# Fourier mixer: channel frequencies 0 to 64 computed, the others mirrored

### Which function is being tuned?

```python
def fourier_mix(u, w_fourier):                 # u: (B, T=2048, 512), 4 groups of 128 channels
    ug = u.reshape(B, T, 4, 128)
    f = jnp.fft.fft2(ug, axes=(1, 3), norm="ortho").real
    return jnp.einsum('btgc,gcd->btgd', f, w_fourier).reshape(B, T, 512)
...
        attn_l = mla_attention(qn_l, qr_l, k_nope, k_rope, v_all)   # 8 heads, 2048 queries, 2304 keys
        four_l = fourier_mix(u_f, w_fourier[l])
        y_lat = jnp.concatenate([four_l, attn_l], axis=-1) @ w_out[l]
        x = x + gt_m * rms_norm(y_lat, g_post_mix[l])
        h2 = modulate(rms_norm(x, g_pre_ffn[l]), sh_f, sc_f)
        x = x + gt_f * rms_norm(swiglu(h2, w_gate[l], w_up[l], w_down[l]), g_post_ffn[l])
```

### What was edited?

The DFT of real channels is even or odd in the channel frequency. The change keeps 64 frequencies of each group (0 to 63) in a `pos` unit of 128 columns for two groups, frequency 64 of all four groups in a third unit of 4 columns, and gets frequencies 65 to 127 from the same pair of sums with the sign of one turned. The position table matmuls go from 64 to 40. The eviction of a `pos` pair writes four half rows in place of two. Frequency 64 is gathered in `s64` and moved by four DMAs into a row of `catT`. The layout of `catT` changes to two groups by 64 rows, so `keep_wfo` writes `w_out` in four quarters in place of one tile.

```diff
-    pos = [(("pos", n, part), 0) for n in range(8) for part in range(2)]
-    jobs += pos[:8] + [(("ada", 3), 85)] + pos[8:] + [(("mid",), 0)] + [(("wfo", i), 102) for i in range(8)]
+    pos = [(("pos", n, part), 0) for n in range(6) for part in range(2) if n % 3 < 2 or part == 0]
+    jobs += pos[:5] + [(("ada", 3), 85)] + pos[5:] + [(("mid",), 0)] + [(("wfo", i), 102) for i in range(8)]
...
-        return [0.216] * (5 if job[2] == 0 and job[1] < 4 else 4)
+        return [0.216] * (5 if job[2] == 0 and job[1] < 3 else 4)
...
-                    m = e.matmul(psum[:, b, g * 128:(g + 1) * 128], lhsT=UT[:, g, ci * 128:(ci + 1) * 128],
-                                 rhs=csc[:, 0:128] if ci < 8 else csc[:, 128:256], start=True, stop=True)
+                if ci < 8:
+                    m = e.matmul(psum[:, b, g * 65:(g + 1) * 65], lhsT=UT[:, g, ci * 128:(ci + 1) * 128], rhs=csc[:, 0:65], start=True, stop=True)
+                elif ci < 16:
+                    m = e.matmul(psum[:, b, g * 64:(g + 1) * 64], lhsT=UT[:, g, ci * 128:(ci + 1) * 128], rhs=csc[:, 128:192], start=True, stop=True)
...
         def position(n, part, c, b):
-            par, g = n // 4, n % 4
+            par, un = n // 3, n % 3
+            out = pb(b, 512, 0, 4) if un == 2 else pb(b)
...
-            return e.matmul(pb(b), lhsT=PQ[:, ci, g * 128:(g + 1) * 128], rhs=tabs[:, ci, :], start=c == 0, stop=c == 3 and (part == 1 or par == 1))
+            return e.matmul(out, lhsT=unit_of(un, ci), rhs=tabs[:, ci, :], start=c == 0, stop=c == 3 and (part == 1 or par == 1))
...
-            return e.matmul(pb(b), lhsT=wf[:, i // 2, :], rhs=wout[:, i // 2, (i % 2) * 512:(i % 2 + 1) * 512], start=True, stop=True)
+            for j in range(2):
+                g = i // 4 * 2 + j
+                m = e.matmul(psum[:, b, j * 256:(j + 1) * 256], lhsT=wf[:, g, :], rhs=wout[:, g, (i % 4) * 256:(i % 4 + 1) * 256], start=True, stop=True)
+            return m
...
         def keep_pq(ci, b):
-            if ci < 16:
-                e.tensor_copy(out=PQ[:, ci, :], in_=pb(b)).then_inc(v_side, 1)
+            groups = psum[:, b, 0:260].rearrange("p (g c) -> p g c", c=65)
+            if ci < 8:
+                e.tensor_copy(out=P64[:, ci, :], in_=groups[:, :, 64])
+                e.tensor_copy(out=PQ[:, ci, :].rearrange("p (g c) -> p g c", g=4), in_=groups[:, :, 0:64]).then_inc(v_side, 1)
+            elif ci < 16:
+                e.tensor_copy(out=PQ[:, ci, :], in_=pb(b, 256)).then_inc(v_side, 1)
...
         def combine(n, part, b):
...
-            e.tensor_tensor(out=catT[:, g, par:1024:2], in0=evenA[:], in1=pb(b), op=ALU.subtract).then_inc(v_half, 1)
-            if par == 0:
-                e.tensor_tensor(out=catT[:, g, 2046:1025:-2], in0=evenA[:, 1:512], in1=psum[:, b, 1:512], op=ALU.add).then_inc(v_side, 1)
-            else:
-                e.tensor_tensor(out=catT[:, g, 2047:1024:-2], in0=evenA[:], in1=pb(b), op=ALU.add).then_inc(v_side, 1)
+            e.tensor_tensor(out=catT[:, 2 * un, there], in0=evenA[:], in1=pb(b), op=ALU.subtract).then_inc(v_half, 1)
+            e.tensor_tensor(out=catT[:, 2 * un + 1, there], in0=evenA[:], in1=pb(b), op=ALU.add).then_inc(v_half, 1)
+            e.tensor_tensor(out=catT[:, 2 * un + 1, back], in0=evenA[:, m0:512], in1=psum[:, b, m0:512], op=ALU.subtract).then_inc(v_half, 1)
+            e.tensor_tensor(out=catT[:, 2 * un, back], in0=evenA[:, m0:512], in1=psum[:, b, m0:512], op=ALU.add).then_inc(v_side, 1)
+
...
+        def keep_wfo(i, b):
+            sl = slice((i % 4) * 256, (i % 4 + 1) * 256)
+            for j in range(2):
+                for half in range(2):
+                    e.tensor_copy(out=wout[j * 64:j * 64 + 64, i // 4 * 2 + half, sl], in_=psum[half * 64:half * 64 + 64, b, j * 256:(j + 1) * 256]).then_inc(v_side if j and half else v_half, 1)
...
-                i = job[1]
-                e.tensor_copy(out=wout[:, i // 2, (i % 2) * 512:(i % 2 + 1) * 512], in_=pb(b)).then_inc(v_side, 1)
+                keep_wfo(job[1], b)
...
-        e.wait_ge(p_side, JOB["mid",] + 1)
+        e.wait_ge(v_side, JOB["mid",] + 1)
+        for g in range(4):
+            e.dma_start(out=catT[g % 2 * 64:g % 2 * 64 + 1, g // 2 * 2 + 1, :], in_=s64[g:g + 1, :]).then_inc(l_s64, 16)
```

More of the change, by code:

```diff
@@ L255, in build @@
     alt_d = din("alt", [128, 512], BF16)
+    csz_d = din("csz", [128, 192], BF16)
     rope_d = din("rope", [4, 128, 2, 512])
@@ L298, in build @@
     QTl = [T("QT%d" % g, [128, 8, 512], BF16, R2 + g * 8 * KB) for g in range(4)]
-    PQ = T("PQ", [128, 16, 512], BF16, R5)
+    PQ = T("PQ", [128, 16, 256], BF16, R5)
+    P64 = T("P64", [128, 8, 4], BF16, R5 + 8 * KB)
+    csz = T("csz_s", [128, 192], BF16, R5 + 8 * KB + 64)
+    s64 = T("s64", [4, 2048], BF16, R5 + 9 * KB)
     catT = T("catT", [128, 8, S], BF16, R3)
@@ L448, in build @@
     l_gate = [sem("l_gate%d" % i) for i in range(2)]
-    l_tab, l_alt = sem("l_tab"), sem("l_alt")
+    l_tab, l_alt, l_s64 = sem("l_tab"), sem("l_alt"), sem("l_s64")
     l_p7x = [sem("l_p7x%d" % i) for i in range(4)]
@@ L697, in channels, with unit_of, row_of @@
             for g in range(4):
-                if ci < 16:
-                    m = e.matmul(psum[:, b, g * 128:(g + 1) * 128], lhsT=UT[:, g, ci * 128:(ci + 1) * 128],
-                                 rhs=csc[:, 0:128] if ci < 8 else csc[:, 128:256], start=True, stop=True)
+                if ci < 8:
+                    m = e.matmul(psum[:, b, g * 65:(g + 1) * 65], lhsT=UT[:, g, ci * 128:(ci + 1) * 128], rhs=csc[:, 0:65], start=True, stop=True)
+                elif ci < 16:
+                    m = e.matmul(psum[:, b, g * 64:(g + 1) * 64], lhsT=UT[:, g, ci * 128:(ci + 1) * 128], rhs=csc[:, 128:192], start=True, stop=True)
                 else:
-                    m = e.matmul(psum[0:1, b, g * 128:(g + 1) * 128], lhsT=u512[:, g:g + 1], rhs=csc[:, 0:128], start=True, stop=True)
+                    m = e.matmul(psum[0:1, b, g * 65:(g + 1) * 65], lhsT=u512[:, g:g + 1], rhs=csc[:, 0:65], start=True, stop=True)
             return m
+        def unit_of(un, ci):
+            return P64[:, ci, :] if un == 2 else PQ[:, ci, un * 128:(un + 1) * 128]
+        def row_of(un):
+            return prow[:, 256:260] if un == 2 else prow[:, un * 128:(un + 1) * 128]
         def position(n, part, c, b):
-            par, g = n // 4, n % 4
+            par, un = n // 3, n % 3
+            out = pb(b, 512, 0, 4) if un == 2 else pb(b)
             if n == 0 and part == 0 and c == 0:
@@ L711, in position @@
                 e.wait_ge(l_tab, 16)
-                e.wait_ge(l_alt, 16)
+                e.wait_ge(l_alt, 32)
             if c == 4:
-                if g == 0:
+                if n == 0:
                     e.wait_ge(v_bfo, 2)
                 for k in range(2):
-                    e.matmul(psum[:, b, 0:1], lhsT=csc[:, 0:128], rhs=bfo[:, k, g:g + 1], start=False, stop=False)
-                return e.matmul(pb(b), lhsT=prow[:, g * 128:(g + 1) * 128], rhs=altt[:], start=False, stop=True)
+                    if un == 2:
+                        e.matmul(psum[0:4, b, 0:1], lhsT=bfo[:, k, :], rhs=csc[:, 64:65], start=False, stop=False)
+                    else:
+                        for j in range(2):
+                            e.matmul(psum[:, b, 0:1], lhsT=csz[:, 64 - 64 * j:192 - 64 * j], rhs=bfo[:, k, 2 * un + j:2 * un + j + 1], start=False, stop=False)
+                return e.matmul(out, lhsT=row_of(un), rhs=altt[:], start=False, stop=True)
             ci = (part * 2 + par) * 4 + c
-            return e.matmul(pb(b), lhsT=PQ[:, ci, g * 128:(g + 1) * 128], rhs=tabs[:, ci, :], start=c == 0, stop=c == 3 and (part == 1 or par == 1))
+            return e.matmul(out, lhsT=unit_of(un, ci), rhs=tabs[:, ci, :], start=c == 0, stop=c == 3 and (part == 1 or par == 1))
         def centre(b):
-            for g in range(4):
+            for un in range(3):
+                out = psum[0:4 if un == 2 else 128, b, un:un + 1]
                 for c in range(4):
-                    e.matmul(psum[:, b, g:g + 1], lhsT=PQ[:, c, g * 128:(g + 1) * 128], rhs=altt[:, 0:1], start=c == 0, stop=False)
-                m = e.matmul(psum[:, b, g:g + 1], lhsT=prow[:, g * 128:(g + 1) * 128], rhs=altt[:, 0:1], start=False, stop=True)
+                    e.matmul(out, lhsT=unit_of(un, c), rhs=altt[:, 0:1], start=c == 0, stop=False)
+                m = e.matmul(out, lhsT=row_of(un), rhs=altt[:, 0:1], start=False, stop=True)
             return m
@@ L748, in project_out @@
                 e.wait_ge(v_side, JOB["wfo", 7] + 1)
+                e.wait_ge(l_s64, 64)
             if t % 4 == 0 and nh == 0 and ch == 0:
@@ L1130, in keep_pq @@
         def keep_pq(ci, b):
-            if ci < 16:
-                e.tensor_copy(out=PQ[:, ci, :], in_=pb(b)).then_inc(v_side, 1)
+            groups = psum[:, b, 0:260].rearrange("p (g c) -> p g c", c=65)
[4 more added lines that the diff above has]
```

(54 more changed lines are left out.)

### What does the profiler show before the change?

The page is one execution under the profiler, slowest core; times in us unless marked ns, Lnnn a source line. Parts: engine busy times, 40 slices in busy tenths (PEclk is TensorE's granted clock), DMA queues, the critical chain, the costliest instruction groups (busy, mean ns, idle before and its releaser), DMA issues.

```text
span 942.0 us, 17865 instructions; the slowest of 8 cores (935.8 to 942.0 us)
## 1 busy us (share of the span) xinstructions
PE 861.9 (92%) x6367; PEld 435.3 (46%) x6367; DVE 331.7 (35%) x558; ACT 445.1 (47%) x669; POOL 187.6 (20%) x206
## 2 busy tenths in 40 slices
PE   0668788989999999999989999999999999999997
PEld 0333343556555555555434444444444444444443
DVE  0226767954334455556342331111112221121112
ACT  3047755969999999999532111111112111111111
POOL 3052312000000233323352110012331000000322
PEclk9979999989999999999999999999999999999999
DMA  9992916553642272242997989577231654410232
GB/s 180 202 245 76 214 39 107 109 87 113 97 69 91 42 162 91 74 109 90 153 228 138 138 132 159 84 105 158 96 120 59 90 79 55 67 25 1 90 134 89
DMA packets 71956, 103.53 MB, mean 110 GB/s; under 512 B 20272, under 2 KB 49456, under 8 KB 71744
## 3 DMA queue, kind: packets, MB, share of 16 engines
q0 software_dynamic: 37792, 46.47, 33.3%
q1 hardware_dynamic: 34080, 55.93, 20.0%
HBM read 125.58 MB, written 16.78 MB: 151 GB/s over the span
## 4 chain that ended last, share of the span: by engine, by line
PE 79%; DMA 5%; issue 5%; DVE 5%; POOL 3%; ACT 2%; DVEq 0%; POOLq 0%; ACTq 0%; SPq 0%
PE ps L850 16%; PE ps L837 15%; PE ps L832 15%; PE ps L661 11%; PE ps L685 7%; PE ps L552 5%; DMA win<-w_in 4%; PE ps L751 3%; PE ps L720 1%; POOL p7x L1455 1%; DMA KT<-krs 1%; DVE p7t L1192 1%; PE ps L744 1%; PE ps L619 1%; POOL rstd L1420 1%
## 5 line engine op out<-in xcount | busy, mean ns | idle before, releaser
L966 ACT ACTIVATE PT<-ps 128x1024 bf16<-128x1024 f32 x230 | 228.0, 1033 | 10.2 <-PE ps L661 6.5
L832 PE MATMUL ps<-h2T,wst 128*128 128x512 bf16 x704 | 166.3, 379 | 2.9 <-ACT sg L978 2.9
L837 PE MATMUL ps<-h2T,wst 128*128 128x512 bf16 x704 | 166.3, 379 | 1.2 <-DVE act L1314 1.2
L661 PE MATMUL ps<-QT,KT 96*128 96x512 bf16 x512 | 163.1, 382 | 2.3 <-ACT PT L966 1.5
L978 ACT ACTIVATE sg<-ps 128x512 f32<-128x512 f32 x88 | 52.6, 597 | 231.8 <-PE ps L832 231.8
L850 PE MATMUL ps<-wd,act 128*128 128x512 bf16 x704 | 152.3, 379 | 2.2 <-DVE act L1314 2.2
L1314 DVE TENSOR_TENSOR act<-sg,ps 128x512 bf16<-128x512 f32 x88 | 60.4, 687 | 218.5 <-PE ps L837 218.2
L685 PEld LDWEIGHTS ps<-Vt,PT 128*128 128x128 bf16 x1840 | 84.8, 97 | 64.5 <-issue 18.5
L832 PEld LDWEIGHTS ps<-h2T,wst 128*128 128x128 bf16 x704 | 68.8, 98 | 86.0 <-issue 3.4
L850 PEld LDWEIGHTS ps<-wd,act 128*128 128x128 bf16 x704 | 68.8, 98 | 85.7 <-issue 3.1
L837 PEld LDWEIGHTS ps<-h2T,wst 128*128 128x128 bf16 x704 | 68.8, 98 | 84.5 <-issue 1.7
(11 more groups left out here) (177 smaller groups left out, 773.9 us busy)
## 6 DMA issues: line engine op xcount, KB each, us to landing
wst<-w_gate POOLq DMA_DIRECT2D x10, 1024.0 KB, 12.4
wst<-w_up POOLq DMA_DIRECT2D x10, 1024.0 KB, 17.3
xst<-x SPq DMA_DIRECT2D x16, 512.0 KB, 9.2
wring<-w_ada POOLq DMA_DIRECT2D x4, 2048.0 KB, 16.8
p7x<-x SPq DMA_DIRECT2D x16, 512.0 KB, 4.7
x1s<-p7x SPq DMA_DIRECT2D x16, 512.0 KB, 3.1
p7x<-x1s SPq DMA_DIRECT2D x16, 512.0 KB, 3.9
out<-p7x SPq DMA_DIRECT2D x15, 512.0 KB, 2.9
```

Source lines behind the costliest of these rows:

```text
L661: s = e.matmul(pb(n % 5), lhsT=k_of(h, n % 18), rhs=QTl[tq][0:96, h, :], start=True, stop=True)
L832: m = e.matmul(pb(6), lhsT=wst[k % 2][0][:, kc, fi * 128:(fi + 1) * 128], rhs=h2T[tok // 512][:, kc, :], start=kc == 0, stop=kc == 7)
L837: m = e.matmul(pb(7), lhsT=wst[k % 2][1][:, kc, fi * 128:(fi + 1) * 128], rhs=h2T[tok // 512][:, kc, :], start=kc == 0, stop=kc == 7)
L966: e.activation(out=pt_of(m)[:], in_=psum[:, n0 % 5:n0 % 5 + k, :].rearrange("p a b -> p (a b)"), func=AF.Exp).then_inc(a_exp, 1)
```

### How fast was the old version?

| | before |
|---|---|
| time, median of 3 | 942.75 us (942.74 to 943.03) |
| the profiled execution: its own time | 943.52 us |
| its span on the slowest core | 942.0 us (cores 935.8 to 942.0) |
| TensorE matmul busy | 861.9 us (92%) |
| ScalarE busy | 445.1 us (47%) |
| VectorE busy | 331.7 us (35%) |
| GpSimd busy | 187.6 us (20%) |
| chain that ended last, TensorE share | 79% |
| mean granted TensorE clock by core | 0.981 to 0.987 |

### What happened to the run time?

Run time went up by 2.0%.

| | before | after |
|---|---|---|
| time, median | 942.75 us | 961.31 us |
| ratio after to before | | 1.020 (95% interval 1.0178 to 1.0222) |
| the profiled execution, and its span | 943.52, 942.0 us | 960.38, 958.8 us |
| TensorE matmul busy | 861.9 us (92%) | 870.0 us (91%) |
| spans of the cores | 935.8 to 942.0 us | 949.3 to 958.8 us |

The median after is of four executions; the ratio leaves out the one of 1003.62 us, in which one die ran at a lower clock.

The account below looks back on a forecast made before the run. The prediction took attention to be bound by TensorE and ScalarE, both nearly full. It summed +7.0 (eviction) + 1.0 (position evictions) - 1.6 (shorter queue) - 1.0 (channel matmuls) = +5.4 us, so 948.1 us, between 943.2 and 951.5 us.

Parts of the forecast that it names:

- Where the change acts: Attention stage: TensorE and ScalarE both nearly full; 60 tiles with side work take 0.500 us each, 0.458 us behind the last job.
- The eviction, +7.0 us: `wfo` jobs in attention: eight evictions need about 13.9 us where the plan leaves 6.6 us; TensorE stands about 7 us.
- The price of four copies, 1.7 us: `wfo` eviction on VectorE: four copies of 256 columns, about 425 ns each, 1.7 us together, replace one of 688 ns.
- The position evictions at unit ends, +1.0 us: Attention unit ends: a `pos` pair's four evictions of about 0.7 us can hold back the normalisation, costing 1 us.
- The shorter queue, -1.6 us: End of attention's side queue: it ends 19 pairs earlier, so 39 more tiles run at ScalarE's pace, gaining 1.6 us.
- The narrower channel matmuls, -1.0 us: Channel matmuls on TensorE: narrower but still planned at the same price; 1.0 us allowed as gain.
- The DMAs of frequency 64: Moves of frequency 64 beside attention: claimed to hide behind the `wfo` jobs, with no term in the sum.
- The way to the other side: Attention: lead covers `wfo` waits, TensorE alone bounds, 5.4 and 1.0 us come off: 936.4 us; chance of faster 0.12.

### Why was the prediction right in its direction and too small in its size?

The kernel took 961.31 us, 18.6 us more than before; the prediction said 948.1 us, 5.4 us more, and at most 951.5 us. The main cause of the outcome is the one it named: each of the eight products of the group map and `w_out` was evicted by one copy of 0.69 us and is now evicted by four that take 1.8 us together, while TensorE, which runs in order, waits for them and attention waits behind it. With one copy put back the kernel took 950.6 us (ratio 1.0067 against 1.020), and with the four copies alone put into the kernel before it took 954.0 us against 944.9 us.

The step that failed is the size of the terms in the sum: those for the eviction (7.0 us for 10.7 measured) and for the position evictions at unit ends (1.0 us for 3.3 measured) counted only TensorE's standing, a little low, and nothing for its clock, which fell to half behind it; and the 1.6 us that it took off for a shorter queue came to 0.5 us at the end of the queue, while that queue brought a new stop earlier.

- **Where the change acts.** That TensorE and ScalarE are both nearly full in attention, so that TensorE's standing becomes time, was right: the whole loss lies there, and the stage behind it takes 488.0 us as before.
- **The eviction, +7.0 us.** The mechanism was right and the size too small: 10.7 us in the tiles concerned, against the run with one copy. From the first of these products to the first output projection the kernel takes 16.4 us on the mean of the cores, in place of 8.5 us before the change and 7.9 us with one copy. That is 7.9 to 8.6 us of standing, about 1 us more than forecast. The rest comes behind it: TensorE did the first scores and projections at half clock, on six of eight cores for 5 to 6 us. Where the clock did not fall, the standing was all there was: when the waits were filled with matmuls whose product nobody reads, the one core that kept its clock took 50.9 us for these tiles, against 42.6 us with one copy and 53.4 us in the kernel after. So half clock cost 2.4 us here, and the prediction had no term for it.
- **The price of four copies, 1.7 us.** Nearly right: it was 1.81 us. Each quarter lasts 422 ns, and the next starts 453 ns after it (12.67 us for 28), while two full copies in a row take 1.29 us though one lasts 0.69 us. The Trainium skill, VectorE: DVE Perf Modes, section "Two Vector instructions with no wait between them", says that an instruction whose input or output starts in another group of 32 partitions than that of the one before starts only when all earlier ones have finished. The quarters change that start each time, and the traces agree: each starts only behind the end of the one before, while two full copies, which start alike, overlap.
- **The position evictions at unit ends, +1.0 us.** The mechanism was right and the size too small. At one unit end four operations stood before the normalisation and TensorE waited 2.2 us; with the order turned there, these tiles took 13.9 us in place of 17.2 us, and the kernel 2.4 us less. With one copy put back, a core whose clock stayed up took 15.6 us, 1.7 us more than with the order turned, and the cores whose clock fell 1.6 us more again. Here too the clock had no term.
- **The shorter queue, -1.6 us.** This step failed in where it put the free tiles and in what the moved jobs would meet. The prediction let the whole queue move up and all 39 tiles come at the end. The job `ada 3` (64 matmuls of 2 columns) may not start before pair 85, and with fewer position jobs ahead of it the queue is empty from tile 154 to 170; the 18 tiles from 154 to 172 took as long as before, 8.9 us. Right behind, among the thin matmuls and with full DMA engines, TensorE stood for 1.2 to 3.4 us on seven of eight cores of the run with one copy, until 1.0 to 1.6 us after a late packet of instructions had landed, and on six of them its clock fell. With that job behind more position jobs, its stretch took 8.7 us in place of 12.3 us. The last 59 tiles, where the gain was looked for, gained 0.5 us.
- **The narrower channel matmuls, -1.0 us.** Right, and a little more: the fastest cores take tiles 36 to 108, which hold them, in 33.9 us in place of 35.4 us.
- **The DMAs of frequency 64** cost nothing: they land in 1.7 to 3.4 us, at least 12 us before they are needed.
- **The way to the other side** (the lead of three groups covers the waits) did not come: ScalarE waited 4.33 us for scores at the first output projection.

The parts shown, by stretches of tiles on the medians of the cores, are 10.7 us for the eviction and 3.3 us for the collision at the unit end; the stop beside `ada 3` and its half clock vary from 0 to 4 us by core. The time is that of the slowest core, which has most of these at once: its span grew by 16.8 us, where the mean of the cores grew by 14.9 us (938.5 to 953.4 us).

With one copy, the eviction put off and the job moved, the kernel took 943.2 us against 942.4 us: 24 matmuls fewer and no gain, since its `y` work (the output projections) then met another unit end and lost 3.7 us there. That kernel is a probe and no mend: with one copy the product lies in `w_out` in an order that does not fit `catT`. What it would take without the loss at that unit end was not measured.

### What carries over to other kernels?

Where an engine runs in order and takes side jobs between its main work, price a job by the eviction that must end before its bank is free again, and compare that with the spacing of the jobs; splitting an eviction by partitions multiplies its price (from 0.69 to 1.81 us here). Work taken off a queue moves every job behind it: look for what each then meets, a gate, an end of a unit, a large transfer. Add a term for TensorE's clock to every wait that thins its work for several microseconds, and give it a range: it cost 0 to 3 us here, by core.

### What did the runs show of the hardware that had not been expected?

- A copy of 64 partitions and 256 columns from PSUM takes 422 ns, one of 128 partitions and 512 columns 688 ns, an operation of 128 partitions and 256 columns 425 ns: time goes by columns, with a fixed part of about 156 ns (an estimate from 422 and 688). The Trainium skill, VectorE: DVE Perf Modes, section "The TRN2 errata — SBUF-src ops pay a fixed extra latency per instruction", gives (N+151)/0.96 ns for an fp32 `tensor_tensor` add of N columns. By it, as an estimate, 256 and 512 columns take 424 and 691 ns; the rows agree for these copies too.
- TensorE's clock fell to half after stretches in which it still worked half of the time (2.45 us of 5, then 0.51). Two score matmuls then took 1.06 us where they take 0.60 us at full clock, and one 0.63 us where it takes 0.38 us: 0.43 and 0.22 us for each further 512 columns. The Trainium skill, TensorE: Matmul & The Clock Gate, section "Wait — 56ns, not 53.3ns?", has 426.7 and 215.7 ns from start to start for 512 columns, and the trace agrees.
- Behind the same stop of 2.2 us some cores of one execution lost their clock and others kept it: 17.2 and 15.6 us for the same tiles.
- Every stop of TensorE of over 1.3 us in attention that the profile puts down to issue, in all eight traces, ended 1.0 to 1.6 us after a 16 KB packet of the DMA kind `instruction` had landed. Such stops, of 1.4 to 5.6 us, also stand near tile 72 on some cores of every kernel, the one before included, and are a part of the spread between cores.
